# Routed tails: the start of the sums from h as split single products, behind the last down products

## The diff under test

GpSimd waits for `h` to land, copies each tile to an fp32r high part (in the room of `xT`) and subtracts to get the low part (in place of `h`). The start of a tile becomes two fp32r products per half, with an fp32r copy of the identity, in place of one fp32 product per half. Both starts now stand behind the last down products. VectorE takes the last split of the next stage's first piece ahead of both splits of the unit's sums, not between them.

```diff
+    h_at = nc.sbuf_base - 4 * T * D
+    ident_r = sb("ident_r", [P, P], F32R)
...
         g.dma_start(h, by_tile(token_sums)).then_inc(sem("scratch_moved"), 16)
+        if r == 0:
+            g.tensor_copy(ident_r, ident).then_inc(sem("sums_parts"), 1)
+        pool.wait_ge(sem("scratch_moved"), 16 * SUMS_MOVED[t])
+        for j in range(T):
+            g.tensor_copy(sum_hi[:, j, :], h[:, j, :]).then_inc(sem("sums_parts"), 1)
+            pool.wait_ge(sem("sums_parts"), 2 * (T * r + j) + 2)
+            g.tensor_tensor(sum_lo[:, j, :], h[:, j, :], sum_hi[:, j, :].bitcast(F32), ALU.subtract)\
+                .then_inc(sem("sums_parts"), 1)
...
+    sum_hi, sum_lo = parts_at("sum_hi", xt_at, T, D), parts_at("sum_lo", h_at, T, D)
...
     def sums_start_tensor(pe, t, j):
-        pe.wait_ge(sem("scratch_moved"), 16 * SUMS_MOVED[t])
+        pe.wait_ge(sem("sums_parts"), 2 * (T * ROUTER[t] + j) + 3)
         for half in range(2):
-            last = nc.tensor.matmul(psum[SCATTER_BANK[j][half]], ident, h[:, j, half * 512:(half + 1) * 512],
-                                    start=True, stop=False)
-        return last
+            cols = slice(half * 512, (half + 1) * 512)
+            nc.tensor.matmul(psum[SCATTER_BANK[j][half]], ident_r, sum_hi[:, j, cols], start=True, stop=False)
+            nc.tensor.matmul(psum[SCATTER_BANK[j][half]], ident_r, sum_lo[:, j, cols], start=False, stop=False)
...
             if final:
-                sums_start_tensor(pe, t, 0)
                 last_down_tensor(pe, last)
                 pe.wait_ge(sem("pickr_ready"), ROUTER[t] + 1)
                 for j in range(T):
-                    if j:
-                        sums_start_tensor(pe, t, j)
+                    sums_start_tensor(pe, t, j)
                     for half in range(2):
                         scatter_tensor(pe, t, j, half)
...
             if final:
-                sums_lo_vector(dve, t, 0)
                 next_piece_vector(dve, t, (3,))
-                sums_lo_vector(dve, t, 1)
+                for half in range(2):
+                    sums_lo_vector(dve, t, half)
```

## The computation

```python
def _hier_moe(...):          # m0 and m1, x = layer_norm(ALPHA * x + ffn)
    ...
    for e in range(MOE_EXPERTS):
        hid = jax.nn.silu(t @ w_gate[e]) * (t @ w_up[e])
        y = y + gate[:, e:e + 1] * (hid @ w_down[e])
...
def _moe_swiglu(h, w_router, w_gate, w_up, w_down):   # m2, h = h + this
    ...
    for e in range(N_EXPERTS):
        y = _swiglu(h, w_gate[e], w_up[e], w_down[e])
        out = out + gates[..., e:e + 1].astype(h.dtype) * y
    return out
```

## Where the time went without the edit

| | before |
|---|---|
| median of 3 runs | 2087.65 us |
| profiled execution, its time | 2087.62 us |
| its span | 2085.9 us |
| busy PE | 2063.1 us (99%) |
| busy DVE | 1686.7 us (81%) |
| busy ACT | 1411.0 us (68%) |
| busy POOL | 140.2 us (7%) |
| move of h from token_sums, issue to landing, median of 3 | 7.2 us |

### Its profile

How to read it: one execution, slowest core, us unless ns; L and a number is a source line. 1 busy time by engine, 2 the same in 40 slices (tenths; PEclk the granted TensorE clock), 3 DMA queues, 4 the chain that set the end, 5 groups by cost and what they waited for, 6 DMA issues and landing times.

```text
span 2085.9 us, 30649 instructions
## 1 busy us (share of the span) xinstructions
PE 2063.1 (99%) x9954; PEld 1683.6 (81%) x9954; DVE 1686.7 (81%) x2270; ACT 1411.0 (68%) x1891; POOL 140.2 (7%) x132
## 2 busy tenths in 40 slices
PE   9999999999999999999999999999999999999999
PEld 8976888868887887888867888888888888888887
DVE  5766998749987656446768999999999999999997
ACT  5754785437885544444535888888888888888886
POOL 1001101002100001111111000000000000000000
PEclk9999999999999999999999999999999999999999
DMA  8417995627984555451434999999999999999995
GB/s 295 153 66 284 402 411 171 240 103 276 403 316 152 201 230 225 185 198 41 162 142 184 402 377 382 375 387 377 381 384 370 386 375 389 376 386 378 365 402 210
DMA packets 88550, 601.59 MB, mean 288 GB/s; under 512 B 10545, under 2 KB 10609, under 8 KB 19985
## 3 DMA queue, kind: packets, MB, share of 16 engines
q1 hardware_dynamic: 79616, 569.88, 69.5%
q0 software_dynamic: 8704, 30.08, 4.8%
q10 hardware_dynamic: 144, 0.52, 0.1%
HBM read 585.12 MB, written 15.32 MB: 288 GB/s over the span
## 4 chain that ended last, share of the span: by engine, by line
PE 92%; DVE 5%; ACT 1%; issue 1%; POOL 0%; DMA 0%; DVEq 0%; ACTq 0%; POOLq 0%
PE bank L532 22%; PE bank L528 22%; PE bank L529 21%; PE bank L519 4%; PE bank L521 4%; PE bank L520 4%; PE bank L1129 2%; PE bank L1605 2%; PE bank L2723 1%; PE bank L3265 1%; PE bank L457 1%; PE bank L1681 1%; DVE pj_lo L565 1%; PE bank L463 1%; PE bank L1724 0%
## 5 line engine op out<-in xcount | busy, mean ns | idle before, releaser
L2037 DVE TENSOR_TENSOR gu_lo<-ffw_gu,gu_hi 128x1024 fp32r<-128x1024 f32 x620 | 754.4, 1236 | 91.0 <-ACT gu_hi L1827 77.2
L1827 ACT CAST gu_hi<-ffw_gu 128x1024 fp32r<-128x1024 f32 x620 | 647.8, 1052 | 88.0 <-PE bank L532 38.9
L528 PE MATMUL bank<-gu_lo,xg_hi 128*128 128x512 f32 x1152 | 462.6, 402 | 0.0
L529 PE MATMUL bank<-gu_hi,xg_hi 128*128 128x512 f32 x1152 | 449.1, 390 | 0.0
L2037 DVE TENSOR_TENSOR dn_lo<-ffw_d,dn_hi 128x1024 fp32r<-128x1024 f32 x293 | 357.2, 1230 | 22.3 <-ACT dn_hi L1835 14.5
L1835 ACT CAST dn_hi<-ffw_d 128x1024 fp32r<-128x1024 f32 x304 | 319.3, 1056 | 57.3 <-PE bank L532 50.1
L532 PE MATMUL bank<-gu_hi,xg_lo 128*128 128x512 f32 x1152 | 356.8, 391 | 0.0
L528 PE MATMUL bank<-dn_lo,hidt_hi 128*128 128x512 f32 x652 | 254.5, 390 | 0.7 <-ACT hidt_hi L1864 0.5
L529 PE MATMUL bank<-dn_hi,hidt_hi 128*128 128x512 f32 x652 | 253.9, 389 | 0.0
L532 PEld LDWEIGHTS bank<-gu_hi,xg_lo 128*128 128x128 f32 x1152 | 216.3, 188 | 46.4
L529 PEld LDWEIGHTS bank<-gu_hi,xg_hi 128*128 128x128 f32 x1152 | 217.1, 188 | 40.3
(11 more groups left out here) (476 smaller groups left out, 2728.7 us busy)
## 6 DMA issues: line engine op xcount, KB each, us to landing
ffw_gu<-in_gate_up_m SPq DMA_DIRECT2D x288, 1024.0 KB, 7.1
ffw_d<-in_down_m SPq DMA_DIRECT2D x144, 1024.0 KB, 8.8
pieces<-in_pieces SPq DMA_DIRECT2D x70, 1024.0 KB, 7.0
ffw_gu<-in_gate_up_ff SPq DMA_DIRECT2D x22, 1024.0 KB, 6.8
ffw_d<-in_down_ff SPq DMA_DIRECT2D x11, 1024.0 KB, 8.8
h<-token_sums POOLq DMA_DIRECT2D x3, 1024.0 KB, 7.2
norm_vec<-in_ln_g POOLq DMA_DIRECT2D x4, 512.0 KB, 4.6
norm_vec<-in_ln_b POOLq DMA_DIRECT2D x4, 512.0 KB, 6.3
```

What stands on the lines that cost most here:

```text
L528: nc.tensor.matmul(bank, a_hi, b_lo, start=start, stop=False)
L529: nc.tensor.matmul(bank, a_hi, b_hi, start=False, stop=False)
L1827: nc.scalar.copy(gu_hi[:, 2 * k:2 * k + 2, :], ffw_gu[:, blk["slot"], 2 * k:2 * k + 2, :])\
L2037: return V.tensor_tensor(out, x, hi.bitcast(F32), ALU.subtract)
```

## Expected

TensorE was taken to bound the kernel almost everywhere, with one chain through TensorE, ScalarE and VectorE ending the routed stages. Gains of 2.5 + 2 × 2.0 = 6.5 us gave 2081.2 us, within 2079.5 to 2085.0.

## Measured

Change in run time: +0.17%.

The changed kernel takes 2090.35 us (median of 16 runs, 2088.67 to 2092.89), the kernel before 2087.05 us (16 runs, 2085.46 to 2088.67): 3.3 us more, ratio 1.0017, 95% interval 1.001 to 1.0024. It is slower, by a little.

The account below looks back on a forecast made before the run.

Parts of the forecast that it names:

- the start that no longer stands ahead of the last down products: Routed tails: without a tile start ahead of them, the last down products and their sums come 1.72 us earlier.
- tile 1's start in m2: Last routed tail, ahead of tile 1's scatter: four single products replace the plain fp32 start, saving 1.72 - 0.92 = 0.80 us.
- the split moved on VectorE: Two earlier routed tails: VectorE's piece split moves ahead of the first split of the sums, giving some 0.3 us each.
- the single products: Tile starts on TensorE: four fp32r products at 0.23 us, 0.92 us a start, replace plain fp32 products holding 1.72 us.
- tile 0's start: Behind the last down products: its 0.92 us falls into the wait for the second half of the split sums, costing nothing.
- GpSimd's four passes: Routed tail, after h lands: four passes take 9.6 us if a copy costs 2.39 us like a subtraction; only tile 1 is delayed.
- the strongest way to a slower kernel: First two routed tails: VectorE and GpSimd hold each other up, eight passes stretching splits about 1 us each; about 2089 us, slower 0.06.

## Looking back

### Why the prediction was wrong

The prediction was 2081.2 us, 6.5 us faster than the 2087.65 us then known, with a range to 2085.0. The kernel takes 2090.35 us and is 3.3 us slower than the kernel before, measured beside it (2087.05 us).

**The cause.** GpSimd's passes over h (a copy and a subtraction for each tile, to make the high and the low part) and VectorE's subtractions with two SBUF operands shut each other out, in all three routed tails. With the passes taken away and products and order kept (ScalarE made the high part, the low part was left out), the kernel took 2079.95 us, 6.6 us less than the kernel before beside it (2086.59 us); with them it took 3.3 us more, so the passes cost 6.6 + 3.3 = 9.9 us. Put alone into the kernel before, where nobody reads their result, they made it 6.3 us slower (2092.88 against 2086.59 us). By stage, in one profiled execution of each kernel and counted from the move of h, they cost the changed kernel 20.44 - 17.20 = 3.2 us in m0, 22.81 - 18.14 = 4.7 in m1 and 108.8 - 106.8 = 2.0 in m2, again 9.9 together.

**Right: what the products and the order bring.** The sum had 1.72 us for the start that no longer stands ahead of the last down products, 0.80 us for tile 1's start in m2, and 0.3 us twice for the split moved on VectorE, together 6.5 us. Without the passes the gain was 6.6 us; by stage 1.6, 1.8 and 2.4 us, where the sum had 2.0, 2.0 and 2.5. The order alone, with plain fp32 starts and no passes, brought 4.0 us of it (2082.59 us), and the single products the other 2.6. That is more than the 0.80 us, for behind the last down products tile 0's start did not go free as long as it was plain fp32: in m1's tail VectorE then waited 0.93 us for TensorE ahead of tile 0's statistics.

**Right in length by luck: GpSimd's four passes.** The prediction took 9.6 us for them, counting a copy like a subtraction at 2.39 us, with tile 0 split at about 622.4 and used near 624.5 in m1. The trace has them from 617.78 to 627.95 us, 10.2 us, tile 0 split at 622.69, and its first product at 624.11. But a copy that nothing holds takes 1.04 us, so four passes alone would be about 2 × (1.04 + 2.39) = 6.9 us; the other 3.3 us are mostly GpSimd waiting for VectorE. Right for its own reason is that TensorE never waited for the split h of a tile.

**The step that failed.** The sum counted GpSimd only by when its result is ready, and put what its passes cost VectorE at nothing. That they hold VectorE up was named as the strongest way to a slower kernel, at about 1 us for each of the eight passes of the first two tails, some 2089 us, and given a chance of 0.06. The way and the size were nearly right: those two tails lost 3.2 + 4.7 = 7.9 us. Only the chance was not, and m2's passes, far ahead of the end, were given no cost even there. In m1's tail the last three piece splits (VectorE's splits of the next stage's first weights) took 8.08 us together, against 3.48 without the passes: 4.6 us held behind the passes, on the very chain on which the 2.0 us were to be gained. Behind them stood the splits of the sums, and TensorE waited 4.3 us for the first. In m2 the passes fell among the splits of weights that TensorE needs at once: it waited 1.5 us there, where the kernel before does not wait, and the tail lost 2.0 of its 2.5 us.

The kernel before already showed it, in its dense stage, where GpSimd makes one down split per block. VectorE's timeline and GpSimd's, kernel before (start us, us, engine, line, operation, [idle before it]):

```profile
810.73 2.17 DVE L2037 TENSOR_TENSOR gu_lo<-ffw_gu,gu_hi 128x1024 fp32r<-128x1024 f32 x1 [1.50 <-ACT gu_hi L1827]
```

```profile
809.42 2.39 POOL L2024 TENSOR_TENSOR dn_lo<-ffw_d,dn_hi 128x1024 fp32r<-128x1024 f32 x1 [14.30 <-ACT dn_hi L1835]
```

GpSimd's subtraction ends at 811.81, VectorE's at 812.90, 1.09 us later, where such a split takes 1.22 us when GpSimd is idle. That is a hold to the end of the other's instruction, and it could have been priced: with a pass of about 2.4 us and VectorE busy most of a tail, each pass holds a split until it ends.

The Trainium skill, SBUF — State Buffer, section "Who interferes with whom", says that a VectorE instruction with two SBUF inputs contends with a GpSimd instruction that reads SBUF. The Trainium skill, SBUF — State Buffer, section "Summary: rules for kernel authors", says that of these two the one that issues second "fully blocks" until the first finishes. The trace agrees: splits held to 1.1 us after a pass's end, and GpSimd's subtraction of h at 3.07 to 3.50 us against 2.39 where nothing held it. The Trainium skill, SBUF — State Buffer, section "Who interferes with whom", says that a VectorE instruction with at most one SBUF input outside the two-port modes does not contend. The trace agrees: the split that reads PSUM took its usual 0.41 us inside a pass.

**A second, smaller cost: the clock.** Behind these waits TensorE ran slower. Windows of the changed kernel (stretch, us, busy time of each engine with instructions, granted clock, DMA share, GB/s):

```profile
629.60:632.40 2.80, 2.72 (x6) 2.15 (x7) 2.23 (x5) 0.00 (x0) 0.00 (x0) 0.50 0.03 6
338.90:342.10 3.20, 0.40 (x2) 0.00 (x0) 3.20 (x4) 0.00 (x0) 0.72 (x1) 1.00 0.00 0
342.10:346.00 3.90, 3.87 (x10) 2.89 (x11) 3.38 (x7) 0.00 (x0) 0.57 (x1) 0.56 0.02 4
```

In m1, behind the 4.3 us wait, the granted clock is 0.50 of full speed, the level of 1.2 GHz, and in m0, behind 2.8 us without a product, 0.56 on average; before, the same stretch of m1 ran at 1.00. Little of it reaches the chain: VectorE's statistics waited 0.5 us in all for TensorE in m1. The clock follows the hold and is not its cause: without the passes neither wait occurs, and the clock stayed at 1.00 over both tails, with the single products and with the plain fp32 starts.

The spans of the two profiled executions differ by 1.9 us only, against 3.3 in the medians. Between the first two tails the execution before lost 1.5 us on the changed one: it had a stretch at a granted clock of 0.63 from 435.0 to 439.6 us, where the changed one ran at 1.00. That is a difference of one execution, and the medians decide.

What stays open: the passes cost 9.9 us in the new order and 6.3 in the old. In both, m1's tail comes to nearly the same length, 22.8 and 22.3 us. That its end is set by GpSimd's last pass and what is held behind it, so that the shorter tail has more to lose, fits this but was not tested. Moving the last piece split back between the splits of the sums, as before, did not help (2091.1 us). How the time divides between GpSimd's copies and its subtractions was not tried.

### What to carry to other kernels

Work that goes to GpSimd is not off the path if VectorE runs subtractions of two SBUF operands meanwhile: count each pass as time taken from VectorE, up to the pass's full length for the instruction that meets it. Here 12 passes made VectorE 12.9 us busier, 1.1 us each, and 9.9 us of it reached the kernel's time. Look in the trace for a VectorE instruction that is longer than its group's usual time beside a GpSimd instruction, and check whether it ends one usual length after GpSimd's end. When a change brings several parts, price the helper's side effects like its own result, since a gain of 6.6 us was turned here into a loss by 12 passes that were themselves in time.

### What was not expected of the hardware

- The hold goes both ways and repeats: in m2 four passes of GpSimd took 1.91, 3.26, 2.03 and 3.26 us, while a copy that met no subtraction of VectorE took 1.04 us (m0, the row below) and a subtraction 2.39 us. The two engines alternate, and each instruction waits out the other's.

```profile
330.12 1.04 POOL L914 CAST sum_hi<-h 128x1024 fp32r<-128x1024 f32 x1 [3.54 <-DMA h<-token_sums]
```

- A held instruction is listed as busy, with the wait inside its duration: 3.35 us for a split of 1.22 us, and no idle time before it. VectorE's busy time rose by 12.9 us with the same number of instructions, and no view of waits put these splits down to GpSimd.
- GpSimd's copy of 128x1024 fp32 to fp32r is much cheaper than its subtraction, 1.04 us against 2.39 us, when nothing holds it.
